# A hybrid decoder step on one core: small products placed among dense ones, the routing reordered, and the router's weights as stationary in four column groups

## The chip, the cores and the metric

One NeuronCore of one Trainium2 chip runs the whole step. It has five engines that run side by side and wait for each other through semaphores: TensorE (PE; PEld is its weight load), VectorE (DVE), ScalarE (ACT), GpSimd (POOL) and SyncE (SP, which here only issues transfers). SBUF is the working memory; PSUM, eight banks of 128 partitions x 2 KB, takes TensorE's results. The metric is the device time of one execution in microseconds (us), lower is better. Everything is in 32-bit floating point; each product written in the program is two MATMUL instructions in the trace.

## What is computed

Two groups of tokens, 256 of a prompt and 8 x 8 of running sequences (together 320 columns), go through one decoder layer: a gated delta-rule branch (A, 4 heads) and a GLA branch (B, 4 heads) in parallel, a gated merge, and a mixture of experts with 4 of 32 experts for each token. Cut to what the change touches:

```
qkv_a, z, alpha, beta, q_b, k_b, v_b, g_b, gk, gate_a, gate_b = split(rms(x) @ w_in)
o_a = head_rms(gated_delta_rule(...)) * silu(z)     # solved in chunks: (I + L)^-1 by doubling block sizes
o_b = head_rms(gla(...)) * silu(g_b)
x   = x + (sigmoid(gate_a) * (o_a @ w_up_a) + sigmoid(gate_b) * (o_b @ w_up_b)) @ w_o
h2  = rms(x)
logits = h2 @ w_router + b_router                    # 320 x 32
top4, gates = top_k(logits, 4), softmax
x   = x + sum over the 4 experts of gate * ((up + 1) * glu(gate_half) @ w_down[e])
```

The experts' weights are 32 x 12.6 MB = 403 MB, and all of them are read.

## The kernel before

Every engine has one list of instructions, written out by hand (`block.tensor`, `block.scalar`, `block.vector`, `block.gpsimd`, `block.sync`). TensorE takes PSUM banks with `take(name)` in the order of `psum_order()`, eight in rotation (`i % 8`), and in the routing as `ROUTING` says; `take` waits until the bank's last reader has freed it. `done`, `full`, `freed` and `free` carry a result from TensorE to its reader and the bank back.

The prologue (inputs to routing) is a single chain of dense and small products. Dense ones are projections of all 320 columns (`fm`, L648: 8 products of 128 x 128 weights, 16 instructions). Small ones stand between them:

- `xT` (L663), the first: the rows of x are turned and scaled, tile by tile (128, 128 and 64 tokens).
- `vb(2)` (L724, its pairs through `halves`, L710): 8 pairs of 64-column products. Behind it the loop over heads spreads rows of gates over all partitions (`gB`, `bB`, L866: products with 4 rows, in two row groups), and `out_gate(0)` follows (L648). The result of `vb2` and the last row `bB3` use the same bank.
- the levels of the triangular inverse (blocks of 2 to 64, `X`, `Y`, `Z`: 64 x 64 products, L917, L938, L952). Behind each of the levels 8, 16, 32 and 64 stands one spread of a one-row product (`nb12` to `nb15`, L960). Behind the last come `rhs_rows(0)` (`rt0`, L977), `gate("ga", 0)` (L648), `new_values(0)` (`v0`), four `k2` (L1021, products of 32 columns in four column groups, `pe.matmul(o[c:c + 32, :], ...)`) and `gate("gb", 0)`.
- the output projection with `w_o` (`wo_part`, L1091) in five pieces, and between them the turning of x (`turn_x2`, L1103), the router's logits (`logits_part`, L1112: hT as stationary 128 x 128, the router's 32 columns moving), the slots of the chosen tokens (`place`, L1124 and L1127, `count`), and the gathering of the first two experts' tokens (`sample_tokens` L1151, `first_tokens` L1141).

The experts follow: two at a time (`pair`), `gate_up` and `down_chunk` with 64 slots each. Their weights pass through a ring of 8 pieces of 2 MB (`load`, L474). Pieces 1, 2, 0, 6 and 7 are asked for behind the last `ua` and the outputs; pieces 4 and 5 lie where `w_o` lies and are asked for when the last product of `w_o` is done; the next ones follow as TensorE frees pieces, the first in two halves:

```python
            full(sp, "wo11")
            load(4, 0)
            load(5, 0)
            e, c = QUAD_ORDER[PIECES]
            sp.wait_ge(half_free, 1)
            sp.dma_start(chunk(0)[:, 0:2048], expert_chunk(e, c)[:, 0:2048]).then_inc(half_full, 16)
```

`half_free` is signalled by the first `gate_up` behind its first eighth (`k == 0`). That `gate_up` itself waits for both halves of the gathered tokens (`xg_done`, L2104 on VectorE), for the turned gates in SBUF (`gtr_done`: `wT`, L1217, and a copy on ScalarE) and for the number of rounds (`cnt_ready`).

Of the kernel before, what the change touches and what calls it, by code (L numbers as in the profile page):

```python
# [21 lines left out]
KD = D // 128  # L22
# [41 lines left out]
def levels_of(s):  # L64
# [4 lines left out]
ROUTING = [("wo2", 2), ("wo00", 3), ("hT2", 4), ("x2s", 5), ("wo01", 6), ("bgu", 7), ("lg2", 0), ("hT00", 2), ("hT01", 3),  # L69
           ("wo10", 4), ("sl2", 5), ("lg0", 1), ("sl0", 6), ("cnt", 3), ("wo11", 7), ("hT10", 2), ("lg1", 5), ("hT11", 6),  # L70
# [3 lines left out]
def psum_order():  # L74
# [22 lines left out]
    o += ["rt0", "ga0", "v0"] + [f"k2{h}" for h in range(HEADS)]  # L97
    upd = [[f"ss{h}0", f"ss{h}1", f"gss{h}0", f"gss{h}1"] for h in range(HEADS)]
    o += ["gb0", "o0", "s0", "ga1", "ks1", "rt2", "gb1", "rt1", "v2", "ga2", "v1"] + upd[0] + ["gb2", "o1", "s1", "o2", "ga3"]
# [24 lines left out]
def build(nc, x_prompt, x_sample, state_gdn, state_gdn_conv, state_gla, norm1_w, w_in, conv_w, a_log, dt_bias,  # L124
# [3 lines left out]
    with ExitStack() as ctx:  # L128
# [76 lines left out]
        gate_b23 = flat(h2b, KD * TOK, (2, TOK))  # L205
        zgb = sb("zgb", [128, 8 * TOK])
# [68 lines left out]
        eps = sb("eps", [128, 1])  # L275
        iota = sb("iota", [128, SLOTS])
# [28 lines left out]
        PRE, FMB, DN = (0, 1), (2, 3), (4, 5)  # L305
# [224 lines left out]
        def _(pool):  # L530
# [91 lines left out]
        def _(pe):  # L622
# [29 lines left out]
            pe.wait_ge(consts, 2)  # L652
            for s in range(3):
# [59 lines left out]

            def vb(s):
# [210 lines left out]
            products("Q")  # L925
            lts = 0
            for b in LEVELS[1:]:
                tiles = [s for s in range(3) if b in levels_of(s)]
                for s in tiles:
# [9 lines left out]
                    done(mm, f"X{s}{b}")  # L939
                for s in tiles:  # L940
# [22 lines left out]
            def gate(nm, m):  # L963

                f, i = m // 4, (m % 4) // 2
                q = P_M + 2 * i if f == 0 else P_M + 6 + 4 * i
                if nm == "gb":
                    q += 1
                panel_in(q)
                done(fm(f"{nm}{m}", q, 128 * (m % 2), hT), f"{nm}{m}")  # L970
# [134 lines left out]

            def logits_part(s, o, ks):
# [3 lines left out]
                for k in ks:  # L1110
                    for r in range(0, 128, n):
                        mm = pe.matmul(o[r:r + n, 0:EXPERTS], hT[:, k, a:a + n], wr[:, k, :], start=(k == 0),  # L1112
# [4 lines left out]
            def place(s):  # L1117

                n = TILE_N[s]
                before = TILE_ORDER[:TILE_ORDER.index(s)]  # L1120
                o = take(f"sl{s}")
                for r in range(0, 128, n):
                    for i, q in enumerate(before):
                        pe.matmul(o[r:r + n, 0:EXPERTS], ones[0:TILE_N[q], 0:n], msk[0:TILE_N[q], q, :], start=(i == 0),  # L1124
                                  stop=False)
                    pe.wait_ge(mask_ready, len(before) + 1)
                    mm = pe.matmul(o[r:r + n, 0:EXPERTS], triu[0:n, 0:n], msk[0:n, s, :], start=not before, stop=True)  # L1127
# [7 lines left out]
            def first_tokens(s, f):  # L1135

                o = p3(bank[f], 4, 2 * SLOTS)
# [1080 lines left out]
```

## Time and profile before

| | |
|---|---|
| three runs | 1312.93, 1314.44, 1315.72 us (median 1314.44) |
| profiled execution | 1312.92 us, of which the profile's span is 1311.2 us |
| TensorE | 1263.6 us busy (96% of the span) |
| VectorE, ScalarE, GpSimd | 425.0, 239.7, 35.5 us busy |
| DMA | 447.97 MB, mean 342 GB/s |

A busy TensorE is one with a product in the array, at whatever clock; the granted clock is a column of its own (1.00 is 2.4 GHz, 0.50 is 1.2 GHz). A chain row is a stretch of the chain that ended last: start, length, engine, and what it did.

### The profile page before, as it was taken

The page shows a single profiled execution, that of the slowest core. Times are in us where ns is not written, and L with a number is a line of the kernel's source. Part 1 is how long each engine was busy: PE and PEld are TensorE (multiplying, and loading weights), DVE is VectorE, ACT ScalarE, POOL GpSimd, SP SyncE. Part 2 cuts the span into 40 slices and gives each one's busy share as a digit, 9 for nine tenths or more (in the row PEclk, how much of TensorE's full clock was granted, in tenths as well). Part 3 has the DMA queues.
Part 4 walks back from the last instruction along what each step waited for, and adds up shares of the span by engine and source line. Part 5 has one row for each costly group of instructions (what it writes and reads, how often), then busy time and mean ns, then how long its engine had stood idle before and what let it go on. Part 6 is the DMA issues. An engine that isn't in the chain of part 4 may idle for free.

```text
span 1311.2 us, 16791 instructions
## 1 busy us (share of the span) xinstructions
PE 1263.6 (96%) x6582; PEld 610.8 (47%) x6582; DVE 425.0 (32%) x816; ACT 239.7 (18%) x466; POOL 35.5 (3%) x84
## 2 busy tenths in 40 slices
PE   7999999999999999999999999999999999999996
PEld 6767686667553443443434334343443424343332
DVE  3546673650253132122322222232122223212123
ACT  3464442300220110101111010110101101010102
POOL 6000000010000000000000000000000000000000
PEclk9999998999999999999999999999999999999999
DMA  9632311347869999999999999999999999999995
GB/s 270 201 96 70 97 35 38 100 141 300 326 238 423 422 410 428 426 429 426 429 429 427 430 427 430 427 429 430 427 430 427 429 429 427 430 428 428 428 426 220
DMA packets 62331, 447.97 MB, mean 342 GB/s; under 512 B 7685, under 2 KB 30297, under 8 KB 37452
## 3 DMA queue, kind: packets, MB, share of 16 engines
q1 hardware_dynamic: 60268, 440.34, 81.8%
q0 software_dynamic: 2016, 6.99, 1.8%
q8 instruction: 31, 0.51, 0.2%
q14 instruction: 16, 0.13, 0.0%
HBM read 442.30 MB, written 5.02 MB: 341 GB/s over the span
## 4 chain that ended last, share of the span: by engine, by line
PE 78%; DMA 18%; DVE 1%; ACT 1%; issue 1%; SPq 0%; ACTq 0%; DVEq 0%
PE bank L710 40%; PE bank L648 16%; DMA ring<-in_w_gate_up_dram 15%; PE bank L1234 5%; PE bank L1159 3%; DMA ring<-in_w_down_dram 3%; PE bank L1091 2%; PE bank L1259 2%; PE bank L917 1%; PE bank L724 1%; PE bank L1151 1%; ACT zgb L1640 1%; PE bank L663 1%; PE bank L1227 0%; PE bank L881 0%
## 5 line engine op out<-in xcount | busy, mean ns | idle before, releaser
L710 PE MATMUL bank<-ring,zgb 128*64 128x512 f32 x2560 | 579.4, 597 | 9.4 <-DMA ring<-in_w_gate_up_dram 7.9
L710 PEld LDWEIGHTS bank<-ring,zgb 128*64 128x64 f32 x2560 | 174.8, 137 | 348.5 <-issue 324.3
L648 PE MATMUL bank<-hTb,ring 128*128 128x320 f32 x640 | 181.3, 442 | 1.3 <-DVE hTb L1727 0.8
L648 PEld LDWEIGHTS bank<-hTb,ring 128*128 128x128 f32 x640 | 122.3, 193 | 56.3 <-issue 9.7
L2121 DVE TENSOR_TENSOR xbuf<-xbuf,bank 128x512 f32<-128x512 f32 x83 | 57.1, 688 | 280.1 <-PE bank L1234 218.5
L710 PE MATMUL bank<-ring,oABb 128*64 128x512 f32 x512 | 114.9, 596 | 6.5 <-DMA ring<-in_w_down_dram 6.5
L1640 ACT COPY zgb<-bank 128x512 f32<-128x512 f32 x32 | 18.7, 585 | 550.8 <-PE bank L710 550.8
L2151 DVE COPY zgb<-bank 128x512 f32<-128x512 f32 x32 | 22.1, 692 | 273.5 <-PE bank L710 273.5
L1159 PEld LDWEIGHTS bank<-oABb,h2b 128*128 128x128 f32 x480 | 59.8, 196 | 34.2 <-issue 34.1
L710 PEld LDWEIGHTS bank<-ring,oABb 128*64 128x64 f32 x512 | 35.1, 137 | 73.2 <-issue 60.7
L1159 PE MATMUL bank<-oABb,h2b 128*128 128x128 f32 x480 | 68.0, 291 | 0.0
L1234 PE MATMUL bank<-hTb 128*128 128x512 f32 x136 | 67.2, 618 | 0.0
L2158 DVE TENSOR_TENSOR qkgb<-bank,masks 128x512 f32<-128x512 f32 x64 | 44.3, 692 | 35.8 <-PE bank L1259 31.6
L1653 ACT COPY hTb<-bank 64x512 f32<-64x512 f32 x62 | 35.9, 579 | 85.4 <-PE bank L710 83.4
L1259 PE MATMUL bank<-ident,zgb 128*128 128x128 f32 x256 | 37.8, 290 | 12.9 <-ACT zgb L1640 12.9
L1259 PEld LDWEIGHTS bank<-ident,zgb 128*128 128x128 f32 x256 | 33.3, 209 | 28.7 <-ACT zgb L1640 28.7
L1234 PEld LDWEIGHTS bank<-hTb 128*128 128x128 f32 x136 | 23.1, 189 | 43.5 <-issue 43.5
L648 PE MATMUL bank<-oABb,ring 128*128 128x320 f32 x128 | 35.9, 435 | 0.1
L1644 ACT ACTIVATE qkgb<-qkgb 128x512 f32<-128x512 f32 x32 | 20.2, 630 | 65.2 <-DVE qkgb L2160 65.2
L648 PEld LDWEIGHTS bank<-oABb,ring 128*128 128x128 f32 x128 | 24.1, 190 | 11.9 <-issue 1.2
L1091 PE MATMUL bank<-ring,h2b 128*128 128x512 f32 x64 | 28.8, 598 | 0.0
L2094 DVE TENSOR_TENSOR qkgb<-iota,vTM 128x192 f32<-128x192 f32 x32 | 11.5, 358 | 50.6 <-ACT hTb L1680 48.4
(414 smaller groups left out, 824.8 us busy)
## 6 DMA issues: line engine op xcount, KB each, us to landing
ring<-in_w_gate_up_dram SPq DMA_DIRECT2D x128, 2048.0 KB, 26.9
ring<-in_w_down_dram SPq DMA_DIRECT2D x62, 2048.0 KB, 29.2
ring<-in_w_in_dram SPq DMA_DIRECT2D x22, 1024.0 KB, 5.7
ring<-in_w_o_dram SPq DMA_DIRECT2D x4, 1024.0 KB, 14.0
ring<-in_w_down_dram SPq DMA_DIRECT2D x4, 1024.0 KB, 19.1
ring<-in_w_up_b_dram SPq DMA_DIRECT2D x2, 1024.0 KB, 5.0
ring<-in_w_up_a_dram SPq DMA_DIRECT2D x2, 1024.0 KB, 5.0
out_dram<-ring POOLq DMA_DIRECT2D x1, 2048.0 KB, 11.3
```

What stands on the lines that cost most here:

```text
L648: mm = pe.matmul(o[0:m, 0:TOK], w[:, k, c0:c0 + m], rhs[:, k, :], start=(k == 0), stop=(k == kk - 1))
L710: mm = pe.matmul(o[64 * f:64 * f + 64, 0:width], lhs, w[f] if isinstance(w, list) else w[:, width * f:width * f + width], start=start, sto ...
L1091: mm = pe.matmul(o[:, :], merged[:, s, k, :], wo_slot(k // 2)[:, c:c + 512], start=(k == 0), stop=(k == KD - 1))
L1159: mm = pe.matmul(o[:, k, :], h2[:, s, 512 * f + c:512 * f + c + 255:2], Psel[:, s, :], start=False, stop=(s == TILE_ORDER[-1]), skip_group ...
L1234: mm = pe.matmul(bank[b][:, :], GTs[:, TILE_0[s]:TILE_0[s] + 128], y_sl[:, 512 * f:512 * f + 512], start=start, stop=True)
L1259: mm = pe.transpose(bank[FMB[q]][:, 128 * j:128 * j + 128], pre[:, q, j:512:4], ident[:, :])
L1640: link(nc.scalar.copy(pre[:, 0, :], bank[PRE[0]][:, :]), pre_done[0], n * 2 + (x + 1))
L1644: link(A(sbuf_[:, :, :, :], gbuf[:, :, :, :], ACT.Sigmoid, scale=ALPHA), sg_ready, n * 2 + (x + 1))
L1653: ins = nc.scalar.copy(y_sl[SLOTS * x:SLOTS * x + SLOTS, 512 * f:512 * f + 512], bank[DN[x]][64 * f:64 * f + 64, :])
L2121: link(TTo(v, v, bank[b][:, :], ALU.add), acc_done, n * 5 + i)
L2151: link(V.tensor_copy(pre[:, 1, :], bank[PRE[1]][:, :]), pre_done[1], n * 2 + (x + 1))
L2158: inner(TTo(dst[:, :, :, :], src, bias, ALU.add))
```

## The change

Dense products and small ones are put in another order on TensorE, with the reads on ScalarE and VectorE to match:

- Ten products of `ones` with `ones` are issued ahead of the first `xT`; nobody reads them.
- The eight spreads `gB`, `bB` go, one at a time, between the eight pairs of `vb(2)`; the last stays behind it, and ScalarE now copies `vb2` between the heads 1 and 2.
- `ga0` moves between the `X` and the `Z` products of level 64; `nb12` to `nb15` leave the levels and stand in two pairs behind `gb0` and `ga1` (their source, `out_roots`, lies elsewhere, so that ScalarE no longer waits for them); `v0` goes behind `k2`.
- Logits of tiles 2 and 0 are computed turned: the router's 32 columns are stationary, four chunks of k in four column groups (`logits_turned`), ScalarE copies the four partial sums to SBUF (`take_turned`), and one more product adds the groups (`logits_sum`, with `sel32`, which GpSimd makes of `ident`). Of tile 1 the first half is done so, the second as before.
- `wo10` is cut in three. `place` is cut in two. The first tokens are gathered in banks 4 and 7 in place of 0 and 1.
- The last `count`, the turned gates `wT`, their copy and the number of rounds go behind the start of the first `gate_up`, which now waits for the first half of the tokens alone and for the second at `k == 4`. VectorE does the tokens before the number of rounds.

```diff
-ROUTING = [("wo2", 2), ("wo00", 3), ("hT2", 4), ("x2s", 5), ("wo01", 6), ("bgu", 7), ("lg2", 0), ("hT00", 2), ("hT01", 3),
-           ("wo10", 4), ("sl2", 5), ("lg0", 1), ("sl0", 6), ("cnt", 3), ("wo11", 7), ("hT10", 2), ("lg1", 5), ("hT11", 6),
+ROUTING = [("wo2", 2), ("wo00", 3), ("hT2", 4), ("x2s", 5), ("wo01", 6), ("bgu", 7), ("lp2", 0), ("hT00", 2), ("hT01", 3),
+           ("lg2", 0), ("wo10", 4), ("sl2", 5), ("lp0", 1), ("lg0", 1), ("sl0", 6), ("cnt", 3), ("wo11", 7), ("hT10", 2), ("lp1", 5), ("hT11", 6), ("lg1", 5),
            ("sl1", 2), ("wT", 4)]
...
+        o += ["ga0"] if b == 64 else []
...
-        if b >= 8:
-            o += [f"nb{9 + LEVELS.index(b)}"]
...
+    o += ["gb0", "nb12", "nb13", "o0", "s0", "ga1", "nb14", "nb15", "ks1", "rt2", "gb1", "rt1", "v2", "ga2", "v1"] + upd[0] + ["gb2", "o1", "s1", "o2", "ga3"]
...
+        PRE, FMB, DN, FIRST = (0, 1), (2, 3), (4, 5), (4, 7)
...
+            step(pool.tensor_tensor(sel32[:, :], ident[:, 0:32], ident[:, 32:64], ALU.add))
+            for g in range(2, 4):
+                step(pool.tensor_tensor(sel32[:, :], sel32[:, :], ident[:, 32 * g:32 * g + 32], ALU.add))
...
+            for _ in range(10):
+                pe.matmul(bank[7][:, 0:128], ones[:, :], ones[:, :], start=True, stop=True)
...
+            def spread_rows(i):
+
+                h, (nm, r) = i // 2, (("gB", 0), ("bB", 32))[i % 2]
+                if i == 0:
+                    pe.wait_ge(consts, 4)
+                    freed(pe, "gbr")
+                    freed(pe, "bbr")
+                o = take(f"{nm}{h}")
...
+                    if k < KD - 1:
+                        spread_rows(k)
...
+            spread_rows(2 * HEADS - 1)
             pe.wait_ge(s_state, 32)
-            pe.wait_ge(consts, 4)
-            freed(pe, "gbr")
-            freed(pe, "bbr")
-            for h in range(HEADS):
-                for nm, r in (("gB", 0), ("bB", 32)):
-                    o = take(f"{nm}{h}")
-                    done(pe.matmul(o[:, 0:TOK], sel[r:r + HEADS, h, :], gb_rows[r:r + HEADS], start=True, stop=True),
-                         f"{nm}{h}")
...
+                if b == 64:
+                    gate("ga", 0)
...
-                if b >= 8:
-                    h = LEVELS.index(b) - 3
-                    if h == 0:
-                        pe.wait_ge(onr_ready, 1)
-                    o = take(f"nb{12 + h}")
-                    done(pe.matmul(o[:, 0:TOK], ones[32 * h:32 * h + 1, :], gsq[32 * h:32 * h + 1, 0, :], start=True, stop=True),
-                         f"nb{12 + h}")
...
+            def spread_out_root(h):
+
+                o = take(f"nb{12 + h}")
+                done(pe.matmul(o[:, 0:TOK], ones[32 * h:32 * h + 1, :], out_roots[32 * h:32 * h + 1, :], start=True,
+                               stop=True), f"nb{12 + h}")
...
-            gate("ga", 0)
-            new_values(0)
...
+            new_values(0)
             gate("gb", 0)
+            pe.wait_ge(onr_ready, 1)
+            for h in range(2):
+                spread_out_root(h)
...
+            for h in range(2, 4):
+                spread_out_root(h)
...
+            def logits_turned(s, o, ks, last):
+
+                n, a = TILE_N[s], TILE_0[s]
+                freed(pe, "hT2" if s == 2 else f"hT{s}{ks[0] // 4}")
+                for k in ks:
+                    g = 32 * (k % 4)
+                    mm = pe.matmul(o[g:g + 32, 0:n], wr[:, k, :], hT[:, k, a:a + n], start=(k < 4), stop=(k in last))
+                if last[0] in ks:
+                    done(mm, f"lp{s}")
+
+            def logits_sum(s, o, more=False):
+
+                n = TILE_N[s]
+                freed(pe, f"lp{s}")
+                for r in range(0, 128, n):
+                    mm = pe.matmul(o[r:r + n, 0:EXPERTS], lgp[:, 0:n], sel32[:, :], start=True, stop=not more)
+                if not more:
+                    done(mm, f"lg{s}")
...
-            logits_part(2, take("lg2"), range(KD))
+            logits_turned(2, take("lp2"), range(KD), range(4, KD))
             turn_x2(0, 0)
             turn_x2(0, 1)
+            logits_sum(2, take("lg2"))
             o = take("wo10")
             wo_part(1, 0, o, range(4))
-            place(2)
-            lg0 = take("lg0")
-            logits_part(0, lg0, range(4))
-            logits_part(0, lg0, range(4, KD))
-            wo_part(1, 0, o, range(4, KD))
-            place(0)
+            place(2, take("sl2"))
+            lp0 = take("lp0")
+            logits_turned(0, lp0, range(4), range(4, KD))
+            logits_turned(0, lp0, range(4, KD), range(4, KD))
+            wo_part(1, 0, o, range(4, 6))
+            logits_sum(0, take("lg0"))
+            wo_part(1, 0, o, range(6, KD))
+            sl0 = take("sl0")
+            place_before(0, sl0)
+            place(0, sl0)
...
+            logits_turned(1, take("lp1"), range(4), range(4))
+            turn_x2(1, 1)
+            freed(pe, "wo10")
+            freed(pe, "wo11")
+            pe.wait_ge(first_ready, 1)
+            sample_tokens(xs, FIRST)
             lg1 = take("lg1")
-            logits_part(1, lg1, range(4))
-            turn_x2(1, 1)
-            for b in (0, 1):
-                freed(pe, ("lg2", "lg0")[b])
-            pe.wait_ge(first_ready, 1)
-            sample_tokens(xs, (0, 1))
+            logits_sum(1, lg1, True)
             logits_part(1, lg1, range(4, KD))
-            for f in range(2):
-                first_tokens(0, f)
-            place(1)
-            done(count(1, cnt), "cnt")
+            sl1 = take("sl1")
+            place_before(1, sl1)
+            first_tokens(0, 0)
+            place(1, sl1)
+            first_tokens(0, 1)
             for f in range(2):
                 first_tokens(1, f).then_inc(xt_full[f], 1)
...
+            def first_weights():
+
+                pe.wait_ge(gate_ready, 3)
+                o = take("wT")
...
+                    if start and k == 4:
+                        pe.wait_ge(xg_done, 2)
...
-            pe.wait_ge(cnt_ready, 1)
-            end = pe.value_load(nit[0:1, 0:1], min_val=QUADS - 1, max_val=QUADS * ROUNDS - 1)
...
-                pe.wait_ge(gtr_done, n + 1)
-                pe.wait_ge(xg_done, n * 2 + 2)
+                if start:
+                    pe.wait_ge(xg_done, 1)
+                else:
+                    pe.wait_ge(gtr_done, n + 1)
+                    pe.wait_ge(xg_done, n * 2 + 2)
...
+                def count_last(part):
+
+                    if part == 0:
+                        done(count(1, cnt), "cnt")
+
+                gate_up(0, 2 * h, i, count_last if start else scatters, start)
+                if start:
+                    first_weights()
+                    freed(pe, "cnt")
...
-            take_vb(2)
             for h in range(HEADS):
+                if h == 2:
+                    take_vb(2)
...
-            roots(3, gsq[:, 0, :], DV, onr_ready)
+            roots(3, out_roots, DV, onr_ready)
...
+            def take_turned(s):
+                n = TILE_N[s]
+                o = full(act, f"lp{s}")
...
-            gates(1)
...
+            dve.wait_ge(s_n2p, 16)
+            for f in range(2):
+                dve.wait_ge(xt_full[f], 1)
+                step(TTo(xTe[:, 4 * f:4 * f + 4, :], p3(bank[FIRST[f]], 4, 128), last(n2p[:, 4 * f:4 * f + 4], 128), ALU.mult),
+                     xg_done)
+                if f == 0:
+                    gates(1)
+            dve.wait_ge(s_late, 96)
+            for s in range(3):
+                norm_rows(s)
             o = full(dve, "cnt")
             free(V.reduce_max(cmax[:, 0:1], o[:, 0:EXPERTS], AX_X), "cnt")
```

## Rows read from the trace of the kernel before

**Rows 1.** The page's 40 slices (32.8 us each): what the DMA engines moved.

```profile
GB/s 270 201 96 70 97 35 38 100 141 300 326 238 423 422 410 428 426 429 426 429 429 427 430 427 430 427 429 430 427 430 427 429 429 427 430 428 428 428 426 220
```

**Rows 2.** Windows of 4 us around the first expert: engines' busy time, PEclk, DMA share, GB/s.

```profile
368.00:372.00 4.00, 4.00 (x13) 1.93 (x13) 0.00 (x0) 1.75 (x2) 0.00 (x0) 1.00 0.00 0
...
384.00:388.00 4.00, 3.65 (x18) 1.61 (x20) 3.83 (x6) 1.49 (x2) 0.00 (x0) 1.00 0.51 162
```

**Rows 3.** The chain that ended last, in the experts' stage: start, length, what.

```profile
489.75 10.45 PE bank L710 x48
...
545.79 10.45 PE bank L710 x48
...
1206.45 33.99 DMA ring<-in_w_gate_up_dram
...
1295.34 1.96 PE bank L710 x8
```

**Rows 4.** Timeline of SP's queue: pieces 4 and 5, then the first half of the next.

```profile
373.61 0.80 SPq L474 DMA_DIRECT2D ring<-in_w_gate_up_dram  x2
...
386.32 0.33 SPq L489 DMA_DIRECT2D ring<-in_w_down_dram  x1
```

**Rows 5.** Timeline of the start: `ones` on GpSimd, `xT` of tile 0, of tiles 1 and 2.

```profile
1.75 0.20 POOL L540 MEMSET ones<- 128x128 f32 x1
...
6.35 3.63 PE L663 MATMUL bank<-ring,xbuf 128*128 128x128 f32 x16 [6.35 <-DVE ring L1721]
...
9.89 3.92 PE L663 MATMUL bank<-ring,xbuf 128*128 128x128 f32 x32
```

**Rows 6.** Windows of 2 us at the two drops of the clock (columns as in rows 2).

```profile
140.00:142.00 2.00, 2.00 (x5) 1.25 (x4) 1.90 (x4) 1.86 (x5) 0.00 (x0) 0.50 1.10 355
...
202.00:204.00 2.00, 2.00 (x5) 1.34 (x4) 0.00 (x0) 0.00 (x0) 0.00 (x0) 0.50 0.00 0
```

**Rows 7.** The chain from `vb(2)` to `out_gate(0)`.

```profile
132.40 3.63 PE bank L710 x32
...
136.39 0.38 ACT vTM L1462
...
138.91 6.25 PE bank L648 x16
```

**Rows 8.** Timeline: the eight spreads `gB`, `bB` behind `vb(2)`.

```profile
135.94 2.42 PE L866 MATMUL bank<-xbuf 4*128 4x320 f32 x16
```

**Rows 9.** The chain from level 8 to `rt2`: spreads, turned rows, dense products, `k2`.

```profile
186.70 0.73 PE bank L960 x2
...
197.74 1.36 PE bank L960 x2
199.10 1.04 PE bank L977 x4
200.15 6.42 PE bank L648 x16
...
207.46 3.57 PE bank L1021 x32
211.03 4.50 PE bank L648 x16
...
222.52 0.44 PE bank L977 x4
```

**Rows 10.** The chain in the routing: logits of tiles 2 and 0, the first `gate_up`.

```profile
353.68 1.05 PE bank L1112 x32
...
359.43 1.90 PE bank L1112 x16
...
384.35 13.97 PE bank L710 x64
```

**Rows 11.** Timeline: the last tokens gathered, the last turned gates, VectorE's two halves.

```profile
380.94 2.15 PE L1141 MATMUL bank<-oABb,xbuf 128*128 128x128 f32 x16 [0.62 <-DVE oABb L2050]
...
382.83 1.42 DVE L2104 TENSOR_TENSOR zgb<-bank,n2p 128x512 f32<-128x512 f32 x2
```

More of the change, by code:

```diff
@@ L94, in psum_order @@
                 o += ([f"Y{s}{b}"] if b != levels_of(s)[-1] else []) + [f"Z{s}{b}"]
-        if b >= 8:
-            o += [f"nb{9 + LEVELS.index(b)}"]
-    o += ["rt0", "ga0", "v0"] + [f"k2{h}" for h in range(HEADS)]
+    o += ["rt0"] + [f"k2{h}" for h in range(HEADS)] + ["v0"]
     upd = [[f"ss{h}0", f"ss{h}1", f"gss{h}0", f"gss{h}1"] for h in range(HEADS)]
-    o += ["gb0", "o0", "s0", "ga1", "ks1", "rt2", "gb1", "rt1", "v2", "ga2", "v1"] + upd[0] + ["gb2", "o1", "s1", "o2", "ga3"]
+    o += ["gb0", "nb12", "nb13", "o0", "s0", "ga1", "nb14", "nb15", "ks1", "rt2", "gb1", "rt1", "v2", "ga2", "v1"] + upd[0] + ["gb2", "o1", "s1", "o2", "ga3"]
     o += upd[1] + ["nrm2", "gb3"] + [f"nb{t}" for t in range(8, 12)]
@@ L275, in build @@
         eps = sb("eps", [128, 1])
+        sel32 = sb("sel32", [128, EXPERTS])
         iota = sb("iota", [128, SLOTS])
@@ L712, in halves @@
                 return mm
+            def spread_rows(i):
[5 more added lines that the diff above has]
+                o = take(f"{nm}{h}")
+                done(pe.matmul(o[:, 0:TOK], sel[r:r + HEADS, h, :], gb_rows[r:r + HEADS], start=True, stop=True), f"{nm}{h}")
             def vb(s):
@@ L925, in _, with gate @@
             products("Q")
+            def gate(nm, m):
+                f, i = m // 4, (m % 4) // 2
+                q = P_M + 2 * i if f == 0 else P_M + 6 + 4 * i
+                if nm == "gb":
+                    q += 1
+                panel_in(q)
+                done(fm(f"{nm}{m}", q, 128 * (m % 2), hT), f"{nm}{m}")
             lts = 0
@@ L1115, in logits_part, with place_before, place @@
                     done(mm, f"lg{s}")
-            def place(s):
+            def place_before(s, o):
                 n = TILE_N[s]
-                before = TILE_ORDER[:TILE_ORDER.index(s)]
-                o = take(f"sl{s}")
                 for r in range(0, 128, n):
-                    for i, q in enumerate(before):
+                    for i, q in enumerate(TILE_ORDER[:TILE_ORDER.index(s)]):
                         pe.matmul(o[r:r + n, 0:EXPERTS], ones[0:TILE_N[q], 0:n], msk[0:TILE_N[q], q, :], start=(i == 0),
                                   stop=False)
-                    pe.wait_ge(mask_ready, len(before) + 1)
-                    mm = pe.matmul(o[r:r + n, 0:EXPERTS], triu[0:n, 0:n], msk[0:n, s, :], start=not before, stop=True)
+            def place(s, o):
+                n, i = TILE_N[s], TILE_ORDER.index(s)
+                pe.wait_ge(mask_ready, i + 1)
+                for r in range(0, 128, n):
+                    mm = pe.matmul(o[r:r + n, 0:EXPERTS], triu[0:n, 0:n], msk[0:n, s, :], start=(i == 0), stop=True)
                 done(mm, f"sl{s}")
@@ L1279, in _ @@
             for b in range(8):
-                pe.wait_ge(pfree[b], max(u for nm, (bb, u) in PSUM_USE.items() if bb == b and nm != "wT") + 1)
-            pe.wait_ge(cnt_ready, 1)
-            end = pe.value_load(nit[0:1, 0:1], min_val=QUADS - 1, max_val=QUADS * ROUNDS - 1)
+                pe.wait_ge(pfree[b], max(u for nm, (bb, u) in PSUM_USE.items() if bb == b and nm not in ("wT", "cnt")) + 1)
             def pair(i, h, start, final=False):
                 n = i * 2 + h
-                pe.wait_ge(gtr_done, n + 1)
-                pe.wait_ge(xg_done, n * 2 + 2)
+                if start:
[3 more added lines that the diff above has]
+                    pe.wait_ge(xg_done, n * 2 + 2)
                 def scatters(part):
+                    if start and part == 0:
+                        pe.wait_ge(gtr_done, 1)
                     if part == 0:
@@ L1349, in _ @@
                 pair(0, h, h == 0)
+            pe.wait_ge(cnt_ready, 1)
+            end = pe.value_load(nit[0:1, 0:1], min_val=QUADS - 1, max_val=QUADS * ROUNDS - 1)
             with pe.Fori(1, end) as i:
@@ L1658, in take_y @@
                         link(ins, yt_done, n * 2 + (x + 2))
-            o = full(act, "wT")
-            step(nc.scalar.copy(GTs[0:EXPERTS, :], o[0:EXPERTS, 0:TOK]), gtr_done)
-            act.wait_ge(cnt_ready, 1)
-            end = act.value_load(nit[0:1, 0:1], min_val=QUADS - 1, max_val=QUADS * ROUNDS - 1)
             def pair(i, h, start=False, final=False):
@@ L1668, in pair @@
                 take_pre(0, n, 2 * h, i)
+                if start:
+                    o = full(act, "wT")
+                    link(nc.scalar.copy(GTs[0:EXPERTS, :], o[0:EXPERTS, 0:TOK]), gtr_done, 1)
                 sigmoid(0, n)
@@ L2100, in _ @@
             step(TS(nit[:, 0:1], cmax[:, 6:7], float(QUADS), -1.0, ALU.mult, ALU.add), cnt_ready)
-            dve.wait_ge(s_n2p, 16)
-            for f in range(2):
-                dve.wait_ge(xt_full[f], 1)
-                step(TTo(xTe[:, 4 * f:4 * f + 4, :], p3(bank[f], 4, 128), last(n2p[:, 4 * f:4 * f + 4], 128), ALU.mult),
-                     xg_done)
-            dve.wait_ge(s_late, 96)
-            for s in range(3):
-                norm_rows(s)
             for s in range(3):
@@ L2132, in pair @@
                 if not final:
-                    dve.wait_ge(g_full[6], n + 1)
+                    if not start:
+                        dve.wait_ge(g_full[6], n + 1)
                     inner(one_hot(Psel, 0, n * 2 + 2))
                     link(one_hot(Psel, 1, n * 2 + 3), p_ready, n + 1)
-                dve.wait_ge(gtr_done, n + 1)
+                if start:
+                    dve.wait_ge(yt_done, 1)
+                else:
+                    dve.wait_ge(gtr_done, n + 1)
                 for y in range(2):
```

50 lines of the change are left out of this document (23 added, 27 removed).

## The prediction

> **What bounds the kernel now.** I read the page's slices first [rows 1]: from slice 13 on (394 us) the DMA engines move some 428 GB/s to the end, while the slices before go up and down. So there are two stages. In the second, the chain of waits [rows 3] shows TensorE alone at first: the same stretch comes again after 545.79 - 489.75 = 56.0 us, two experts. Two experts' weights are 25.2 MB, which take 58.8 us at 428 GB/s. TensorE is thus faster than the stream, uses up the pieces loaded ahead, and late in the stage waits for transfers (the row at 1206.45). The end is the stream's end (1295.3) plus a tail of 16 us. The stream's bytes and rate aren't touched; what can move is when it starts to run without a hole.
>
> That start is set by TensorE. The windows around the first expert [rows 2] show an idle DMA (0 GB/s from 368 to 372), and the timeline of SP [rows 4] why: pieces 4 and 5 are asked for at 373.61, when the last product of `w_o` ends. A second hole follows (162 GB/s from 384 to 388, some 2.5 us lost of 4), until the first `gate_up`, begun at 384.35 [rows 10], has done its first eighth and the next half piece is asked for at 386.32. So the time moves one for one with TensorE's clock time at the end of `w_o`, and with the way from there to the first `gate_up` by at most those 2.5 us. The prologue is one chain of TensorE's products, so I cost it stretch by stretch. The windows also show two drops of its granted clock to 0.50 (1.2 GHz), each over dense products [rows 6]. Before the first, TensorE did the eight spreads and then waited for ScalarE; before the second, one-row spreads and 64 x 64 products.
>
> **The change part by part.** Durations are of the profiled execution, 1312.9 us (span 1311.2 and 1.7 around it), 1.5 us below the median of the runs; I take the same gain from both.
>
> *Start.* `xT` of tile 0 takes 3.63 us for 16 instructions, 0.227 each; tiles 1 and 2 take 3.92 for 32, 0.123 each [rows 5]: the first run at the low clock. Ten products of `ones` are 20 instructions. They can start when `ones` is written (1.95), and at 0.227 end at 6.5, 0.15 behind the start of tile 0 (6.35). The clock was up when tile 1 began, 3.5 us behind TensorE's first product; with work from 1.95 on, tile 0 stands later than that and should run fast: 16 x 0.104 = 1.7 less. I take **-1.6**; the ends are -1.7, and +0.15 if the clock rises no earlier. The idle wait for x hides the ten products. The first `w_in` panel is asked for long before the dense products and TensorE waits for none behind them.
>
> *`vb(2)` and the spreads.* Now the pairs take 3.63 us, 0.45 each [rows 7], and the eight spreads 2.42, 0.30 each, because `gB` and `bB` lie in different row groups and run side by side [rows 8]. One at a time between pairs they can't: a spread has all 128 columns, a pair all 128 rows. The nearest row is the one-row spread of two instructions, 320 columns, amid 64 x 64 products: 0.73 us [rows 9]. A dense product's 16 such instructions take 4.50, so two are 0.56, and the change of tile shape to and fro costs 0.17. Then seven pairs with a spread and one without are 7 x 1.18 + 0.45 = 8.7 us, to 141.1. The last spread needs the bank of `vb2`: hand-off 0.36 (from 136.03 to 136.39) and two copies of 0.38 on ScalarE, a wait of 1.1 that did not stand there; behind it on TensorE is `out_gate(0)`, and for its result waits ScalarE's next table and copies, then TensorE again. Spread 0.73: `out_gate(0)` starts at 143.0 in place of 138.91. At full clock it takes 4.50 in place of 6.25, and ends at 147.5 in place of 145.2: **+2.3**. The ends: -1.1, if spreads at 0.30 pass beside the pairs; +4.1, if `out_gate(0)` keeps its 6.25.
>
> The Trainium skill has the rule that speaks against this ("TensorEngine Tiling (Array Packing)", Tiling Modes): a change of tiling mode, not of the tile alone, drains the array. The 0.17 above agrees; it gives no price in time, and by the rule alone the mix would lose, as I have it.
>
> *Levels.* Four spreads leave: 3 x 0.73 and one of 1.36 at the low clock, 3.55 in all [rows 9]. They return in two pairs of different row groups, 0.73 each: -2.1. Nothing hides the four now: the chain names them each time. Level by level the next `X` of tile 0 needs subtractions that VectorE does while tile 1's products run, so at most part of 0.73 turns into a wait. `ga0` now stands between `X` and `Z` of level 64 and covers ScalarE's copies. Without spreads and with `ga0` between, I take the full clock: 4.50 for 6.42, and `rt0` 0.44 for 1.04, -2.5. Sum **-4.6**; the other end is -0.6 (pairs serial, clock as before). `v0` behind `k2` costs nothing: `k2` (3.57) covers ScalarE's copy of `rt0`. On VectorE the four multiplications come behind the picks of `k2`, while TensorE does `gb0`.
>
> *Routing up to the end of `w_o`.* Tile 2's logits are 32 instructions in 1.05 us, 0.033 each [rows 10]; turned 16: 0.53 + 0.17, and their sum, 4 instructions, 0.30: no gain. Tile 0's are 16 in 1.90. Turned, four column groups run at once: `k2`, so made, takes 3.57 / 32 = 0.112 for 512 columns [rows 9], so 128 are 0.028, 0.45 + 0.17, and the sum 0.3: -1.0. Two more cuts in `wo10` are two changes of shape, +0.4, and the sum of tile 2 waits a little for ScalarE's copy (0.38 at most, by [rows 7]): +0.15. **-0.5**. The other copy is covered by two chunks of `wo10`; without cover each hop costs 0.36 + 0.38 = 0.74. Ends: -1.0 and +1.1.
>
> *From there to `gate_up`.* The last tokens are gathered by 380.94 + 2.15 = 383.09 [rows 11]; VectorE's two halves, `wT` and its copy follow, and `gate_up` starts at 384.35. The first half is read while the second is gathered, so `gate_up` follows at once: **-1.3**, inside the 2.5 of the hole. Two products more for tile 1's logits are balanced by `place`'s first part done earlier. What is put off (last `count`, `wT`, number of rounds) is needed behind a `gate_up` of 13.97 us; SP's queue asks for the number of rounds only behind the first quad. Loads on SP keep their order; the earlier end of `w_o` is their gain. GpSimd's three additions for `sel32` are needed in the routing alone; they delay what GpSimd does next by under 1 us, early in the prologue, where it is far ahead of TensorE.
>
> Sum: -1.6 + 2.3 - 4.6 - 0.5 - 1.3 = **-5.7**: 1307.2 for the profiled execution, **1308.7** on the median.
>
> **The rivals.**
> 1. *The clock falls as before*: a small product among dense ones is still small. For it: the low clock held through dense products [rows 6]. Against: the order is another at both places. `out_gate(0)` +1.75 and `ga0`, `rt0` +2.5: 1313.0. The Trainium skill ("TensorE: Matmul & The Clock Gate", HAM oscillation) puts drops down to pauses of TensorE; by it the second drop has no cause here, since the chain shows TensorE at work through the levels, and order alone would not cure it.
> 2. *Spreads pass beside the pairs*: -1.1 for +2.3, 1305.3. Against it: the 0.73.
> 3. *ScalarE's hops stall the routing*: three at 0.74, 1310.9. ScalarE loads tables between, which speaks for it; `wo10` in between speaks against.
> 4. *The stream hides it*: its earlier loads are done by 368, and it then idles 5 us (to 373.61); only a gain above that is lost. 1314.4 if nothing comes through.
> 5. *Slower: the mix itself runs at the low clock.* Pairs and spreads of 8.7 us double (+8.7) and `out_gate(0)` keeps 6.25 (+1.75): 1319.2. For it: spreads stood before the first drop, and the mix holds as many. It decides (above 1317.0) once the low clock covers some 6.6 of the 8.7 us.
>
> **How the numbers follow.** Forecast 0.52 (1306.0 to 1311.9), rival 1 0.17, rival 2 0.10, rival 3 0.12, rival 4 0.03, rival 5 0.06. 0.2% is 2.6 us, about what runs of this kernel tell from no change: faster is below 1311.8, with the forecast (but for 0.02 at its edge) and rivals 2 and 3, 0.72; same 0.17 + 0.03 + 0.02 = 0.22; slower 0.06. The range, 1304.0 to 1314.3, leaves out rival 5, most of rival 4 and what lies beyond the forecast's bounds.
>
> **What would show it.** `xT` of tile 0 near 2 us; the stretch from the first pair to the end of `out_gate(0)` 15.1 us (12.8 now) with a wait for ScalarE before the last spread; PEclk 1.00 from 130 to 210; level periods 0.7 shorter, `ga0` at 4.50; `gate_up` about 9.5 us behind the end of `w_o` (10.7 now); from there the same 910 us of stream. Wrong would be: a mix much shorter or longer than 8.7 us, a PEclk of 0.50 anywhere in the prologue, a stream with a longer hole at the start, or TensorE waiting for copies in the routing.

## The result: the changed kernel is 0.4% slower, and its profile

The changed kernel takes 1319.3 us (median of 14 runs, 1315.6 to 1322.1), the kernel before 1313.1 in the runs beside it: 1.0042 times the time before, 95% interval 1.0034 to 1.0050. The forecast was 1308.7, and the range given reached to 1314.3. The profiled execution of the changed kernel is one of its quickest: 1315.7 us, span 1314.0, so 2.8 us above the span before. What the other runs add is told at the end of this section.

The stream first. The page's slices of the changed kernel, and the chain that ended last in its experts' stage (start, length, what; they answer to [rows 1] and [rows 3]):

```profile
GB/s 273 198 96 70 65 66 31 75 138 334 269 263 420 424 411 426 427 427 428 429 428 428 429 429 426 430 429 427 429 429 428 428 429 429 426 430 428 426 428 227
```

```profile
493.16 10.45 PE bank L717 x48
...
549.20 10.45 PE bank L717 x48
...
1258.80 34.06 DMA ring<-in_w_down_dram
```

The same plateau, and the same 56.0 us for two experts: the second stage is as it was. SP's timeline has the same two requests as [rows 4]:

```profile
377.93 0.80 SPq L476 DMA_DIRECT2D ring<-in_w_gate_up_dram  x2
389.17 0.33 SPq L491 DMA_DIRECT2D ring<-in_w_down_dram  x1
```

From the second request to the end of the span it is 1314.0 - 389.17 = 924.8 us, before 1311.2 - 386.32 = 924.9. So all of the +2.8 arises ahead of the first `gate_up`, on TensorE. The experiments below bear this out: over all twelve profiles this request moves by 19 us (379.28 to 398.35), and the span always ends some 924 to 927 us behind it. The start is as forecast (timeline, answers to [rows 5]; the first dense product starts at 13.21, before at 14.59):

```profile
2.01 4.02 PE L659 MATMUL bank<-ones 128*128 128x128 f32 x20 [2.01 <-POOL ones L542]
6.56 2.05 PE L670 MATMUL bank<-ring,xbuf 128*128 128x128 f32 x16 [0.52 <-DVE ring L1794]
...
13.21 4.54 PE L653 MATMUL bank<-hTb,ring 128*128 128x320 f32 x16 [0.78 <-DVE hTb L1800]
```

The chain over `vb(2)`, now mixed with the spreads, up to `out_gate(0)` (answers to [rows 7, 8]; a pair is L717, a spread L729):

```profile
131.03 0.58 PE bank L717 x4
131.61 0.73 PE bank L729 x2
...
134.96 1.04 PE bank L717 x4
136.01 1.36 PE bank L729 x2
...
144.60 1.08 PE bank L717 x4
...
145.76 0.38 ACT vTM L1526
...
146.15 0.38 ACT vTM L1527
...
146.58 1.43 PE bank L729 x2
148.00 6.52 PE bank L653 x16
```

The first three units of pair and spread, of which the first is shown, take 0.58 + 0.73 = 1.31 us each. From 134.96 on a unit takes 2.40, and `out_gate(0)` 6.52: the low clock. The windows of 4 us show it, and show that it does not come back at the second place (compare [rows 6]):

```profile
132.00:136.00 4.00, 4.00 (x19) 1.33 (x17) 3.69 (x10) 2.50 (x8) 0.00 (x0) 0.87 0.01 2
136.00:140.00 4.00, 4.00 (x11) 1.52 (x12) 2.42 (x5) 0.61 (x2) 0.00 (x0) 0.50 0.00 0
...
200.00:204.00 4.00, 3.73 (x82) 3.44 (x78) 2.65 (x7) 1.26 (x4) 0.00 (x0) 1.00 0.00 0
```

PEclk is 0.50 (1.2 GHz) from about 135 to 152 us; TensorE was busy for 4.00 of the 4 us in which it fell. From there to the end of the prologue it is 1.00. The stretch from the first pair to the end of `out_gate(0)` is 154.52 - 131.03 = 23.5 us, where [rows 7] give 12.8.

The chain from the levels to `rt2` (answers to [rows 9]), then the routing and the first `gate_up` (to [rows 10, 11]):

```profile
203.56 4.50 PE bank L653 x16
208.07 1.07 PE bank L975 x16
209.14 0.59 PE bank L990 x4
...
218.69 0.74 PE bank L981 x4
...
225.72 0.74 PE bank L981 x4
...
227.55 0.44 PE bank L990 x4
```

```profile
358.35 0.70 DVE xbuf L2090
...
360.21 0.22 ACT h2b L1663
...
360.56 0.31 PE bank L1138 x4
...
364.74 0.57 PE bank L1129 x16
...
374.46 3.45 PE bank L1108 x8
...
384.07 2.99 PE bank L1180 x24
...
387.20 3.65 PE bank L717 x16
```

Laid against the rows before, the way to the stream splits so:

| stretch | before | after | difference | forecast |
|---|---|---|---|---|
| to the first pair | 132.40 | 131.03 | -1.4 | -1.6 |
| first pair to end of `out_gate(0)` | 12.8 | 23.5 | **+10.7** | +2.3 |
| to `rt2` (start) | 77.4 | 73.0 | -4.3 | -4.6 |
| to the end of `w_o` | 151.1 | 150.4 | -0.7 | -0.5 |
| to the first `gate_up` (start) | 10.8 | 9.3 | -1.5 | -1.3 |
| sum | | | +2.8 | -5.7 |

(The end of `w_o` is 373.58 before, and 374.46 + 3.45 = 377.91 after.)

The remaining 3.6 us, from the profiled 1315.7 to the median, go with the clock too: each run lists its span and its mean granted clock. The three runs at 0.992 have spans of 1313.9 to 1314.6 us, the four at 0.989 1317.7 to 1320.3, the one at 0.987 1320.4. A mean clock lower by 0.005 over 1317 us is 6.6 us lost, and from the mean of those three to 1320.4 it is 1320.4 - 1314.2 = 6.2.

### The profile page after: what moved, and what is told of

Same layout as the page of the kernel before. It is cut to its first block, busy times and chain, and to the rows that moved or that the text cites. A ratio compares the mean times of both kernels' runs of the same rounds, so it can differ in the third digit from the quotient of the medians.

```text
span 1314.0 us, 16829 instructions
## 1 busy us (share of the span) xinstructions
PE 1270.9 (97%) x6594; PEld 609.2 (46%) x6594; DVE 424.4 (32%) x816; ACT 240.4 (18%) x469; POOL 36.6 (3%) x87
## 4 chain that ended last, share of the span: by engine, by line
PE 78%; DMA 18%; DVE 2%; ACT 1%; issue 1%; SPq 0%; DVEq 0%; ACTq 0%
PE bank L717 41%; PE bank L653 16%; DMA ring<-in_w_gate_up_dram 15%; PE bank L1283 5%; PE bank L1198 3%; DMA ring<-in_w_down_dram 3%; PE bank L1108 2%; PE bank L1310 2%; PE bank L743 1%; PE bank L929 1%; PE bank L1190 1%; ACT zgb L1713 1%; PE bank L729 1%; PE bank L670 0%; PE bank L1276 0%
## 5 line engine op out<-in xcount | busy, mean ns | idle before, releaser
L717 PE MATMUL bank<-ring,zgb 128*64 128x512 f32 x2560 | 579.6, 597 | 8.9 <-DMA ring<-in_w_gate_up_dram 8.1
L717 PEld LDWEIGHTS bank<-ring,zgb 128*64 128x64 f32 x2560 | 174.0, 137 | 348.3 <-issue 324.5
L717 PE MATMUL bank<-ring,oABb 128*64 128x512 f32 x512 | 114.9, 596 | 5.7 <-DMA ring<-in_w_down_dram 5.6
L717 PEld LDWEIGHTS bank<-ring,oABb 128*64 128x64 f32 x512 | 35.2, 137 | 72.3 <-issue 60.8
```

The lines of the kernel that those rows point to most:

```text
L717: mm = pe.matmul(o[64 * f:64 * f + 64, 0:width], lhs, w[f] if isinstance(w, list) else w[:, width * f:width * f + width], start=start, sto ...
```

## The experiments

Each but the last changes one thing, in the changed kernel, in a variant of it or in the kernel before. Ratios are to the kernel before, timed on the same chip, with 95% intervals; "stretch" is the time from the first pair to the end of `out_gate(0)`.

**The spreads taken out of the mix.** The theory is that the mix, run at the low clock, costs all that is lost and more; its rival, that the loss lies elsewhere in the change. All else stays as changed.

```diff
-                    if k < KD - 1:
-                        spread_rows(k)
...
-            spread_rows(2 * HEADS - 1)
             pe.wait_ge(s_state, 32)
+            for i in range(2 * HEADS):
+                spread_rows(i)
...
+            take_vb(2)
             for h in range(HEADS):
-                if h == 2:
-                    take_vb(2)
```

> The changed kernel, with the eight spreads gB, bB in one block behind vb(2) as before, and ScalarE's copy of vb2 ahead of them. Theory 1: the mix of pairs and spreads at the low clock makes the change slow and the other terms are as forecast (-8.0 us together). Then the stretch from the first pair to the end of out_gate(0) is back near 12.8 us (23.6 in the changed kernel), and the time is 1304 to 1309 us, below the kernel before. Rival: the change loses somewhere else (the profiled run of it was only 2.8 us longer in its span, the median 6.2): then 1312 or more.

1308.3 us, 0.9953 [0.9936, 0.9970]. The chain is that of [rows 7] again:

```profile
132.86 3.63 PE bank L717 x32
...
139.38 6.25 PE bank L653 x16
```

The stretch is 12.8, and with it the change turns from a loss into a gain: 11.0 us between the two medians, for one part of the edit. (The two profiles lie only 7.2 us apart: the profiled run of this kernel has two more falls of the clock, of 3.4 us each, at 14 and at 1280 us.)

**The mix alone**, put into the kernel before:

```diff
+                    if k < KD - 1:
+                        spread_rows(k)
...
+            spread_rows(2 * HEADS - 1)
...
-            for h in range(HEADS):
-                for nm, r in (("gB", 0), ("bB", 32)):
-                    o = take(f"{nm}{h}")
...
-            take_vb(2)
             for h in range(HEADS):
+                if h == 2:
+                    take_vb(2)
```

> The kernel before with the mix alone: spreads between the pairs of vb(2), the last behind, the copy of vb2 between heads 1 and 2. Theory 1: the stretch is 10.8 us longer than before as in the profiled changed kernel, or more where the low clock lasts longer: 1322 to 1328 us. Rival (the mix costs what shapes cost, 2.3, and the loss lies elsewhere): 1314 to 1317.

1324.0 us, 1.0075 [1.0059, 1.0092]: 11.0 us above the kernel before. Here the clock falls later in the mix, at its fifth spread (0.98), and stays low through `out_gate(0)`; the stretch is 22.0, which is 9.2 us above the 12.8 before. The second fall of [rows 6] is also still there, and a fall of 3.4 us at 83 us, ahead of the mix, makes up the rest of the 10.8 us between the two spans. So the two kernels agree: the mix costs 9 to 11 us in its stretch in either.

```profile
140.45 0.58 PE bank L710 x4
141.04 0.98 PE bank L722 x2
142.02 1.05 PE bank L710 x4
143.07 1.36 PE bank L722 x2
...
150.24 6.91 PE bank L648 x16
```

**The same mix with full rows.** What in the mix lets the clock fall? It differs from what was there in the order of shapes and waits, and in that products with 4 of 128 rows now alternate with the pairs. The first kernel here keeps the place, the order, the columns and the wait, and makes each spread with 128 rows: a column of `ident` broadcast as stationary, all of `gb_rows` moving (the sum picks the same row).

```diff
-                done(pe.matmul(o[:, 0:TOK], sel[r:r + HEADS, h, :], gb_rows[r:r + HEADS], start=True, stop=True), f"{nm}{h}")
+                done(pe.matmul(o[:, 0:TOK], ident[:, r + h:r + h + 1].to_broadcast([128, 128]), gb_rows[:, :], start=True, stop=True),
+                     f"{nm}{h}")
```

> The changed kernel, each spread as a product with 128 rows (a column of the identity, broadcast, as stationary, over all rows of the same moving tile) in place of 4 rows. It takes the same columns and the same place. Theory 1a: it is the products with few rows that go before the fall of the clock; then PEclk stays 1.00 through the mix, which takes some 9 us to its last pair, and the time is 1307 to 1311. Theory 1b: it is the changes of tile shape and the waits in them; then the clock falls as in the changed kernel, 1316 or more.

1310.3 us, 0.9973 [0.9962, 0.9983]. Chain, then windows of 4 us:

```profile
140.36 0.58 PE bank L717 x4
140.94 0.73 PE bank L729 x2
141.68 0.61 PE bank L717 x4
...
143.18 0.81 PE bank L729 x2
143.99 4.32 PE bank L653 x16
```

```profile
136.00:140.00 4.00, 4.00 (x20) 1.48 (x18) 3.78 (x7) 1.48 (x4) 0.00 (x0) 1.00 0.00 0
140.00:144.00 4.00, 3.08 (x15) 1.35 (x14) 0.98 (x2) 1.51 (x5) 0.00 (x0) 1.00 0.12 15
```

A unit takes the same 1.31 us as with 4 rows, so the time on the array is the same; but the clock stays at 1.00 to the end of the stretch, which is 148.31 - 132.46 = 15.9. Even the wait for ScalarE ahead of the last spread stands there and doesn't bring the fall. The median is where theory 1a put it. This also gives what the mix costs without the clock: 15.9 - 12.8 = +3.1.

The second kernel asks whether it is the 4 rows or that the product is confined to one of the four row groups: 32 rows, all of the group.

```diff
+                done(pe.matmul(o[:, 0:TOK], ident[r:r + 32, r + h:r + h + 1].to_broadcast([32, 128]), gb_rows[r:r + 32, :], start=True, stop=True),
+                     f"{nm}{h}")
```

> The changed kernel with each spread of the mix made with 32 rows (one whole row group) in place of 4; columns, place and order as in the changed kernel. With 128 rows in that place a pair and a spread took 1.31 us, as with 4, and the clock stayed at 1.00; the median fell from 1319.3 to 1310.3. Theory A: the number of rows that hold work decides, so 32 rows stand nearer to 128 than 4 rows do: low clock in the mix under 10 us in place of 17 us or none at all, median 1310 to 1315. Rival B: a product confined to one row group decides, however many of its rows are filled: 14 to 17 us at 0.50, median 1318 to 1320.

1313.7 us, 1.0003 [0.9987, 1.0018]: between the two, as theory A has it, and its ten runs lie far apart (1310.2 at a mean clock of 0.999, 1319.1 at 0.991). In its profile the whole mix runs at full clock, and the fall comes at its end, over the last spread and `out_gate(0)`:

```profile
142.56 0.61 PE bank L717 x4
...
144.07 1.08 PE bank L729 x2
145.14 5.89 PE bank L653 x16
```

So the row group alone doesn't decide: the same sum made with 4, 32 and 128 rows gives medians of 1319.3, 1313.7 and 1310.3, though two of the ten runs with 32 rows (1318.0 and 1319.1) lie where rival B put them all. The rows that were added have only zeros as weights, and with 32 rows they hold only zeros in the moving tile too (with 128, half of them hold what else lies in that buffer). One thing more differs between 4 rows and the two others, and no run takes it apart: their stationary is a broadcast column of `ident` in place of `sel`. Between 32 and 128 rows that is the same.

**Two spreads at a time.** Spreads of different row groups run side by side [rows 8]; two behind every second pair keep the mix and halve the switches.

```diff
-                    if k < KD - 1:
+                    if k in (1, 3, 5):
+                        spread_rows(k - 1)
+                        spread_rows(k)
+                    if k == KD - 2:
                         spread_rows(k)
```

> The changed kernel, spreads between the pairs of vb(2) two at a time (gB and bB of one head, side by side in two row groups) behind pairs 1, 3 and 5, gB3 behind pair 6, bB3 last. Four stops in place of seven: at full clock 8 x 0.45 + 4 x 0.73 = 6.5 us for the mix. Theory 1a or 1b: fewer spreads alone in the array, so a shorter low clock or none, 1308 to 1316. If only the number of spreads counts, as in the changed kernel, 1317 to 1320.

1309.4 us, 0.9969 [0.9957, 0.9982]. Two spreads take 0.74 (`133.75 0.74` in the chain), as one does; the clock falls over `out_gate(0)` alone (6.21), and the stretch is 147.82 - 132.74 = 15.1. Here, too, all eight spreads have 4 rows, and the mix runs at full clock: few rows alone do not bring the fall, and how often or how long they stand in the mix counts as well. Theories 1a and 1b both allow it; that the number of spreads alone counts (1317 to 1320) is ruled out.

**The changed kernel once more**, to see whether the low clock in the mix is always there:

> The changed kernel as it is, one more profile. Its first profile (span 1314.0 us, mean granted clock 0.992) gave the mix 10.8 us more than the kernel before; its median lies 3.6 us above that profile, and its other runs list mean clocks of 0.987 to 0.992. Theory A: the low clock in the mix is always there and its length differs, or other products fall too; then this span is 1314.0 plus half of what the trace shows of low clock above the 17.1 us of the first profile, and the stretch from the first pair to the end of out_gate(0) is 23 to 25 us. Rival B: something other than the clock is slower in the usual run (a wait, the stream); then a span of 1317 us shows the same low clock as the first profile.

One run: span 1314.7 us, mean clock 0.992. As in the mix alone, the fall comes at the fifth spread (0.98, and 1.05 for the pair behind it), not behind the third as in the first profile; the stretch is 154.70 - 132.74 = 22.0, short of the 23 to 25 expected. There is one more low window, over dense products from 81 to 84 us (PEclk 0.61 from 80 to 84), and with it the low clock of the prologue is 17.1 us in both profiles. Theory A, in that the low clock in the mix is there again and differs in length; a run as long as the median was not caught in a profile, so where its further low clock lies stays open.

**The fall that was there before.** [Rows 6] show a fall over `out_gate(0)` in the kernel before as well. The kernel with the spreads behind `vb(2)`, and these with 128 rows:

> The kernel with the eight spreads behind vb(2), each made with 128 rows in place of 4 (the same columns). With 128 rows they cannot run side by side, so eight take 8 x 0.56 = 4.5 us in place of 2.4. Theory A: the fall of the clock over out_gate(0), which the kernel before has too, also hangs on products of 4 rows: out_gate(0) then takes 4.50 us in place of 6.25, and the stretch to its end is 12.8 + 2.1 - 1.75 = 13.1 us, 1308.7 on the median. Rival B: that fall hangs on TensorE's wait for ScalarE ahead of out_gate(0): it keeps 6.25, the stretch is 14.9 us, and the median 1310.4.

1308.2 us, 0.9957 [0.9944, 0.9970].

```profile
132.48 3.60 PE bank L717 x32
136.08 4.50 PE bank L729 x16
140.59 4.32 PE bank L653 x16
```

`out_gate(0)` runs at full clock, as theory A has it, and the stretch is 12.4 (13.1 forecast). The eight take 4.50 in place of 2.42, which covers ScalarE's copies: the wait is gone with the fall, so this run alone doesn't tell the two causes apart. The run with 128 rows in the mix speaks for the rows: it has a wait for ScalarE, and no fall.

**The levels' spreads put back**, behind the levels where [rows 9] have them, `ga0` staying between `X` and `Z`:

```diff
+                if b >= 8:
+                    if b == 8:
+                        pe.wait_ge(onr_ready, 1)
+                    spread_out_root(LEVELS.index(b) - 3)
...
-            for h in range(2):
-                spread_out_root(h)
```

> The kernel with the eight spreads behind vb(2) (median 1308.3 us), with the four spreads of one row back behind the levels 8, 16, 32 and 64, where the kernel before has them; ga0 stays between X and Z of level 64 and v0 behind k2. Theory A: the second fall of the clock hangs on these few-row spreads among small products: it comes back, ga0 takes 6.3 to 6.5 us in place of 4.50 or rt0 twice its time, and with the spreads' 3.5 us for 1.5 the median is 1308.3 + 2.1 + 1.75 to 2.5 = about 1312.5. Rival B: it was the order (ga0 as cover) that cured it: clock 1.00 there, only the spreads' own 4 x 0.73 - 1.5 = 1.4 us come back, 1309.7.

1307.8 us, 0.9959 [0.9946, 0.9972], and the chain:

```profile
185.02 0.73 PE bank L951 x2
...
193.71 1.07 PE bank L966 x16
194.78 4.50 PE bank L655 x16
199.29 1.07 PE bank L982 x16
200.36 0.73 PE bank L951 x2
...
217.63 0.44 PE bank L996 x4
```

All four spreads are back and the clock doesn't fall in the levels: rival B, though its time (1309.7) is missed. From the spread of level 8 to `rt2` it is 217.63 - 185.02 = 32.6 us, in [rows 9] 222.52 - 186.70 = 35.8. So 3.2 us of the levels' gain are the order (`ga0`, and `v0` behind `k2`), and with it the clock. The spreads' own share is about 1.2 us (from the chain's row of 112 level products ahead of them, 178.88 here, to `rt2` it is 38.75 us, with the spreads moved 218.62 - 181.03 = 37.59), too little for the medians.

**The ten products of `ones` left out** (spreads behind `vb(2)`; then the same with 128 rows):

```diff
-            for _ in range(10):
-                pe.matmul(bank[7][:, 0:128], ones[:, :], ones[:, :], start=True, stop=True)
```

> The kernel with the eight spreads behind vb(2) (median 1308.3 us), without the ten products of ones ahead of the first xT. Theory A, the prediction's start term: tile 0 takes 3.63 us again in place of 2.05 to 2.30 and the whole is 1.4 to 1.6 us later: 1309.8. Rival B: the profile of the kernel with them shows a granted clock of about 0.8 over the first dense product (6.23 us in place of 4.54), which takes the gain back; if the ten products bring that, they are worth nothing on the median, and this one stays at 1308.3 with the first dense product at 4.54.

> Three edits of this study together: the eight spreads behind vb(2) and not in the mix, each with 128 rows, and without the ten products of ones; the rest as changed. Behind vb(2) alone gave 1308.3 us, with 128 rows 1308.2, without the ten products 1307.2. Theory A: the two gains are apart (out_gate(0) at 4.3 us in place of 6.25, no low clock over the first dense products): stretch from the first pair to the end of out_gate(0) 12.4 us, low clock under 4 us before 300 us, median 1306.9. Rival B: a fall of the clock that is avoided at one place comes at another (the two kernels with 128 rows have one of 3.4 us at 376 us, which the others lack); then the median stays at 1307.2 to 1308.3.

1307.2 us (0.9958 [0.9945, 0.9971]) without them against 1308.3 (0.9953) with; with 128 rows 1310.2 (0.9967 [0.9955, 0.9978]) against 1308.2 (0.9957). The intervals overlap both times, so their worth is open: a gain of the forecast's 1.6 us is not shown. In the traces they do bring the first dense product forward: it starts between 12.9 and 13.9 us in the eight profiles with them, 14.6 to 15.8 in the four without. But a low clock of 3.4 us over dense products ahead of the mix, at 14 us or at 81 to 83, shows in six of those eight and in two of the four. The second of these kernels was meant to join three edits and didn't gain: its stretch is 12.4 as forecast, but 0.50 comes up at 83 us and at 377 us. Its median lies above what theory A and rival B gave; rival B is nearer.

## Why the prediction was wrong

**The step that failed** is the term "`vb(2)` and the spreads", which sized the mix at full clock: "7 x 1.18 + 0.45 = 8.7 us", then `out_gate(0)` at full clock, where "it takes 4.50 in place of 6.25", +2.3 with an end of +4.1. It measured +10.7. Of that, 3.1 are shapes and the hand-off, as the run with 128 rows shows (a unit is 1.31 in place of 1.18, some 0.9 over seven of them: the price of the change of shape was put on the spread alone, 0.73 for 0.56, but the pair beside it rises too, 0.58 for 0.45), and about 7.6 are the clock. It is rival 5, given 0.06. That its 1319.2 lies so near the median of 1319.3 is luck: by its sum the profiled execution would be 1312.9 + 4.75 = 1317.7, and it is 1315.7, since the first three units ran at full clock; the median lies 3.6 us above that, for more low clock that no profile shows, and the 1314.4 that the sum starts from is 1313.1 over more runs. Its own argument, "spreads stood before the first drop, and the mix holds as many", was the right reading of [rows 6 to 8]. What I did wrong was to take the new order as a reason against a fall (rival 1's "the order is another at both places") although the order put products of 4 rows, which stand ahead of a fall in [rows 7, 8], over more than three times as long a stretch: in [rows 8] they pass in 2.42 us, in the mix they were to be spread over 8.7.

**The other terms held.** The start gave -1.4 for -1.6. The levels gave -4.3 for -4.6, though not by the sizes given: the order and the clock are worth 3.2 in place of 2.5, the spreads 1.2 in place of 2.1. Of that, 0.63 is bookkeeping: the prediction counted the spread of 1.36 at the low clock with the spreads, the experiment counts it with the clock. A cost of 0.4 was also left out: the eight instructions behind each of the two moved pairs take 1.09 in place of 0.89 (`219.43 1.09 PE bank L1010 x8`, before `215.53 0.89 PE bank L997 x8`). The routing gave -0.7 for -0.5, with the wait for ScalarE's copy where it was put (the row `360.21 0.22 ACT h2b L1663` and the sum behind it, for which TensorE waits 0.5 where 0.38 at most was given), and the way to `gate_up` -1.5 for -1.3: `gate_up` starts with the first half of the tokens, and the stream behind it is the same to 0.1 us. With the mix at its measured size the forecast's sum is -5.7 + 8.4 = +2.7, and the profile has +2.8.

**The rivals.** Rival 1 (clock as before) is half right: `out_gate(0)` kept the low clock, within the longer fall of rival 5, and `ga0` and `rt0` did not. Rival 2 (spreads pass beside the pairs) didn't occur: a unit of 1.31 at full clock rules it out for one spread at a time. Of rival 3's three hops one is seen up to the end of `w_o`, the 0.5 us above in place of 0.74, and that stretch is still shorter. Rival 4 (the stream hides it) fails: with the mix undone, the request of 386.32 moves to 380.23, 6.1 us earlier, and the span falls by 4.4 (the fall of the clock at 1280 us, behind a wait for a transfer, accounts for the other 1.7); without the ten products to 380.15, and the span falls by 6.8.

The Trainium skill ("TensorE: Matmul & The Clock Gate", HAM oscillation) ties falls of the clock to pauses of TensorE, and I took from it that order alone wouldn't cure the second one. Here order alone did (levels' spreads back, 1.00 throughout the levels), and the long fall began with TensorE busy for 4.00 of 4.00 us, as the profile counts it. The measurement decides: in this kernel a TensorE that the profile shows as busy is no sign that its clock will hold.

**A version that beats both kernels** is the change without its mix: 1308.3 us, some 5 us below the kernel before, and near what was forecast for the whole. The variants of 1307.2, 1307.8 and 1308.2 aren't told apart from it by their intervals.

## What to carry to other kernels

Before you interleave small products with larger ones to fill gaps, look at what the granted clock did behind such products in the trace you have, and price the mix at both clocks: here that was the difference between +3 and +11 us, with the same instructions. In this kernel products of few rows were best kept together and short; where one must stand among others and can use all 128 rows in the same time, try giving it all of them (worth 9 us of the median in the mix, nothing measurable in the short block). And a term of a sum that stands on a clock holding is a chance, not a size: give it the weight of the rows that speak against it.

## What was not expected of the hardware

- Two products alike in columns, place and time on the array (0.73 us) differ in what the granted clock does around them: with 4 rows of work 0.50 for some 17 us (changed kernel) and 13.7 us (mix alone), with 128 rows 1.00 throughout the mix. Three sizes in the same place speak for the rows, with the form of the stationary as the one rival left between 4 and 32; and the mix with two spreads of 4 rows at a time shows that rows alone do not decide. Why, no run here tells.
- Kernels that avoid a fall at one place show one at another; that the one brings the other is not shown. The three kernels with spreads of 128 rows have one near 376 us, over the gathering of the first tokens, in the one profile taken of each, which none of the nine other profiles has; near 81 us some executions have one and some don't, and there, too, products of one row (0.82 us for eight instructions) and of 16 rows (1.34 us for four) stand just ahead.
- The same program loses a different amount to the clock from run to run: the changed kernel's mean is 0.987 to 0.992, 6 us of time.
